# Full 512-token matmuls in the convolution, the FFN and the S5 tap loop of a two-layer encoder trunk

## The chip, the cores and the metric

The kernel runs on the 8 cores of one Trainium2 chip, one batch element on each core; the cores share no data. The metric is device time in microseconds (us) of the slowest core, lower is better. A trace is one profiled execution, read on its slowest core (core 5).

## The reference, cut to what matters

```python
# x (8, 4096, 1024); two layers; each: mixer, cross-attention (256 memory tokens), SwiGLU FFN
def conformer_conv(a, g, ...):               # even layer, one half of its mixer
    h = a * sigmoid(g)                       # 512 channels
    h = causal depthwise conv, 31 taps (h) + conv_b
    return silu(layernorm(h, ln_g, ln_b))
def s5_layer(u, ...):                        # odd layer's mixer, 512 channels
    # groups of 16 channels, 64 complex diagonal states per group
    x_t = A x_{t-1} + B u_t ;  y_t = Re(C x_t) + d_skip * u_t
# odd mixer: u = rmsnorm(x) @ o_w_in ; o = gelu(y) @ o_w_out ; x += o[:1024] * sigmoid(o[1024:])
def swiglu(xn, wg, wu, wd):                  # 1024 -> 2816 -> 1024
    return (silu(xn @ wg) * (xn @ wu)) @ wd
```

## The kernel before

The 4096 tokens of a core are done in 8 tiles of 512 tokens (`tile`, line 687), one after the other. Inside a tile everything lies channel-major in SBUF: 128 channels on the partitions, the 512 tokens along the free dimension (`xT`, `xn`, `bigbf`, `bigf`). A tile goes through six stages in order: `l0_mixer`, `cross_attn(0)`, `ffn(0)`, `l1_mixer`, `cross_attn(1)`, `ffn(1)`. Nearly every step is done for two halves of 256 tokens (`h` in `HS`, columns `CS[h]`), so that one half's norm or evacuation runs beside the other half's matmuls. The order on each engine is the order in which the Python emits the instructions. `Sched` (line 43) adds a semaphore wait wherever a buffer is read or rewritten; there is no planner. Buffers are followed per half (`hb_xn[h]`, `hb_bb[h]` and so on).

Every instruction is recorded in a helper, so the profile's lines are those of helpers: L183 is every matmul (`mm`), L187 a transpose, L197 every ScalarE activation, L200 tensor_tensor, L209 scalar_tensor_tensor, L212 a copy or cast, L215 a reciprocal, L224 a DMA. Products are told apart by their tiles: `ps<-xn,ring` is a matmul of the normalized activations with a weight slab, `ps<-hbuf,ring` the convolution, `ps<-bigbf,ring` an FFN down projection, an output projection or, with 64 columns, an S5 product, `ps<-bigbf,ktap` the S5 taps.

Weights stream from HBM for every tile into a ring of three SBUF slabs (`ring`, `load_slab` line 242). The fp32 weights go over POOL's queue and are cast on the way; the bf16 slabs (`scr_diag`, `scr_s5`) go over SP's queue. A load waits for the last matmul that reads the slab three loads earlier. PSUM has 8 banks, taken in turn (`bank`, line 232).

The places that the change and the prediction touch:

- Convolution (from line 826): each of 4 channel blocks `fc` is 31 matmuls, a diagonal weight per tap and `hbuf` shifted by one token per tap, summed in one bank. It is done per half: 4 x 2 x 31 = 248 matmuls of 256 columns for a tile. An Identity activation adds the bias. Then the LayerNorm sums over channels with `ones_f` matmuls of fp32 (first of `bf`, then of its squares).
- FFN (from line 924): six slabs `s` hold gate and up weights for 4, 4, 4, 4, 4 and 2 hidden blocks `hc`. For each half and each `hc`: 8 matmuls for gate, 8 for up, a Silu by ScalarE into `scr`, a product by VectorE. Then three down slabs with 3, 3 and 2 output blocks `dc`; for each half and `dc`: 22 matmuls and a residual add (`resid_add`).
- S5 (from line 970): first stage, 4 slabs of 64 matmuls whose moving operand is `u3[cc][:, :, s]`, 64 tokens at a step of 8; VectorE then runs the scan over the 64 blocks of 8 tokens and ScalarE writes the block states `xs_re`, `xs_im` into `bigbf`. Second stage, for each of four channel blocks `cc` a PSUM bank viewed as `o3[p, n, l]` (n 64 blocks, l 8 tokens): first the tap loop at line 1058, 8 matmuls over `tau`, 512, 448, ... down to 64 columns, then at line 1061 for each token place `l` 8 matmuls of 64 columns whose moving operand is contiguous (`xs`) and whose output `o3[:, :, l]` has a step of 8. The next load, `o_w_out`, takes the slab that `cc` = 1 used.

Of the kernel before, what the change touches and what calls it, by code (L numbers as in the profile page):

```python
# [8 lines left out]
AF = mybir.ActivationFunctionType  # L9
ALU = mybir.AluOpType  # L10
# [6 lines left out]
HC = 22  # L17
# [150 lines left out]
class KB:  # L168
# [513 lines left out]
    def scr_next(self):  # L682
        i = self.scr_rr % 8
        self.scr_rr = i + 1
        return self.scr[:].rearrange("p a b -> p (a b)")[:, i * 256:(i + 1) * 256], self.hb_scr[i]

    def tile(self, ti):
        t0 = ti * T
        HS = (0, 1)
        xtok = self.bigf[:].rearrange("p a b -> p (a b)").rearrange("p (t d) -> p t d", t=4)  # L690
        allbf = [b for h in HS for b in self.hb_bf[h]]
        tokb = lambda tb: [self.hb_bf[h][k] for h in HS for k in (2 * tb, 2 * tb + 1)]
        self.dma("sp", xtok, self.x_d[t0:t0 + T, :].rearrange("(t p) d -> p t d", p=128), [], allbf)
        for h in HS:
            for dc in range(8):
                pb, bpb = self.bank()
                for k in range(2):
                    tb = 2 * h + k
                    self.tr(pb[:, k * 128:(k + 1) * 128], xtok[:, tb, dc * 128:(dc + 1) * 128], tokb(tb), [bpb])
                dst = self.xT[:, dc, h * 256:(h + 1) * 256]  # L700
                if dc % 2 == 0:
                    self.act(dst, pb[:, 0:256], AF.Copy, [bpb], [self.hb_xT[h][dc]])
                else:
                    self.cp(dst, pb[:, 0:256], [bpb], [self.hb_xT[h][dc]])
        for ph in self.phases:
            if ph == "l0mix":
                self.l0_mixer(ti)
            elif ph == "l1mix":
                self.l1_mixer(ti)
            elif ph in ("ca0", "ca1"):  # L710
                self.cross_attn(int(ph[2]))
            elif ph in ("ffn0", "ffn1"):
                self.ffn(int(ph[3]))
        otok = xtok
        for tb in range(4):
            h = tb // 2
            cs = slice(tb * 128, (tb + 1) * 128)
            banks = []
            sm = self.small
            ssq = sm[:, 32 + 2 * (tb % 2):34 + 2 * (tb % 2)]  # L720
            bss = self.hb_small[h][4 + tb % 2]
            for half in range(2):
                pb, bpb = self.bank()
                for j in range(4):
                    dc = half * 4 + j
                    self.tr(pb[:, j * 128:(j + 1) * 128], self.xT[:, dc, cs], [self.hb_xT[h][dc]], [bpb])
                banks.append((pb, bpb))
                if self.final_norm:
                    s_ = self.scr[:, (self.scr_rr // 2) % 4, :]
                    k0 = ((self.scr_rr // 2) % 4) * 2  # L730
                    self.scr_rr = (k0 + 2) % 8
                    bs_ = [self.hb_scr[k0], self.hb_scr[k0 + 1]]
                    self.act(s_, pb, AF.Square, [bpb], bs_ + [bss], accum=ssq[:, half:half + 1])
            if self.final_norm:
                rs = sm[:, 36 + (tb % 2):37 + (tb % 2)]
                brs = self.hb_small[h][6 + tb % 2]
                self.tt(rs, ssq[:, 0:1], ssq[:, 1:2], ALU.add, [bss], [brs])
                self.act(rs, rs, AF.Sqrt, [brs, self.b_const], [brs], bias=self.epsb[:], scale=1.0 / D)
                self.recip(rs, rs, [brs], [brs])
                for half in range(2):  # L740
                    pb, bpb = banks[half]
                    self.stt(otok[:, tb, half * 512:(half + 1) * 512], pb, rs, self.fg[:, half * 512:(half + 1) * 512],
                             ALU.mult, ALU.mult, [bpb, brs, self.b_const],
                             [self.hb_bf[0][2 * tb + half], self.hb_bf[1][2 * tb + half]])
            else:
                for half in range(2):
                    pb, bpb = banks[half]
                    self.cp(otok[:, tb, half * 512:(half + 1) * 512], pb, [bpb],
                            [self.hb_bf[0][2 * tb + half], self.hb_bf[1][2 * tb + half]])
        self.dma("sp", self.out_d[t0:t0 + T, :].rearrange("(t p) d -> p t d", p=128), otok, allbf, [self.b_out])  # L750
# [11 lines left out]
    def l0_mixer(self, ti):  # L762
        p = self.p
        bb, bf = self.bigbf, self.bigf
        HS = (0, 1)
# [60 lines left out]
        for half in range(2):  # L826
            dg, bdg = self.load_slab(self.diag_d[half].rearrange("p (a b) -> p a b", b=128), 62, 128, q="sp",
                                     R=[self.b_diag])
            for h in HS:
                bbf = self.hb_bf[h]  # L830
                for f2 in range(2):
                    fc = half * 2 + f2
                    base = f2 * 31
                    pb, bpb = self.bank()
                    Rh = [bdg, self.hb_h[fc][0], self.hb_h[fc][1]] if h == 0 else [bdg, self.hb_h[fc][1], self.hb_h[fc][2]]
                    for k in range(31):
                        self.mm(pb[:, 0:256], dg[:, base + k, :], self.hbuf[:, fc, h * 256 + k:h * 256 + k + 256],
                                k == 0, k == 30, Rh, [bpb])
                    self.act(bf[:, 4 + fc, CS[h]], pb[:, 0:256], AF.Identity, [bpb, self.b_const], [bbf[4 + fc]],
                             bias=self.gv[:, G_CB + fc:G_CB + fc + 1], scale=1.0)  # L840
                    if h == 1:
                        self.cp(self.hbuf[:, fc, 0:30], self.hbuf[:, fc, 512:542], [self.hb_h[fc][2]], [self.hb_h[fc][0]])
        for h in HS:
            bbb, bbf = self.hb_bb[h], self.hb_bf[h]
            pm, bpm = self.bank()
# [78 lines left out]
    def ffn(self, li):  # L924
# [6 lines left out]
        for s in range(6):  # L931
# [6 lines left out]
            for k, wname in enumerate(("ffn_w_gate", "ffn_w_up")):  # L938
                src = p[wname][li][:, c0:c0 + nh * 128].rearrange("(c p) f -> p c f", p=128)
                self.dma("pool", slot[:, :, k * 512:k * 512 + nh * 128], src, [], [bsl])  # L940
            for h in HS:
                bbb, bxn = self.hb_bb[h], self.hb_xn[h]
                for j in range(nh):
                    hc = s * 4 + j
                    pg, bpg = self.bank()
                    for dc in range(8):
                        self.mm(pg[:, 0:256], slot[:, dc, j * 128:(j + 1) * 128], self.xn[:, dc, CS[h]], dc == 0, dc == 7,
                                [bsl, bxn[dc]], [bpg])
                    pu, bpu = self.bank()
                    for dc in range(8):  # L950
                        self.mm(pu[:, 0:256], slot[:, dc, 512 + j * 128:512 + (j + 1) * 128], self.xn[:, dc, CS[h]],
                                dc == 0, dc == 7, [bsl, bxn[dc]], [bpu])
                    s_, bs_ = self.scr_next()
                    self.act(s_, pg[:, 0:256], AF.Silu, [bpg], [bs_])
                    self.tt(bb[:, hc, CS[h]], s_, pu[:, 0:256], ALU.mult, [bs_, bpu], [bbb[hc]])
        for s in range(3):
            ndc = 3 if s < 2 else 2
            d0 = s * 3
            wd, bwd = self.load_w(p["ffn_w_down"][li], d0 * 128, ndc * 128)
            for h in HS:  # L960
                bbb = self.hb_bb[h]
                for j in range(ndc):
                    dc = d0 + j
                    pb, bpb = self.bank()
                    for hc in range(HC):
                        self.mm(pb[:, 0:256], wd[:, hc, j * 128:(j + 1) * 128], bb[:, hc, CS[h]], hc == 0, hc == HC - 1,
                                [bwd, bbb[hc]], [bpb])
                    self.resid_add(h, dc, pb, bpb)

    def l1_mixer(self, ti):  # L970
        p = self.p
# [81 lines left out]
        for cc in range(4):  # L1053
# [1 line left out]
                                     .rearrange("p (a b) -> p a b", b=128), 64, 128, q="sp", R=[self.b_s5d])  # L1055
            o3 = py[cc][0].rearrange("p (n l) -> p n l", l=8)
            bo = py[cc][1]
            for tau in range(8):
                self.mm(o3[:, :, tau:8], kt[:, cc * 8 + tau, :], u3[cc][:, :, 0:8 - tau], tau == 0, False,
                        [bkt] + both(self.hb_bb, cc), [bo])  # L1060
            for l in range(8):
                for jj in range(4):
                    q = cc * 4 + jj
                    for part in range(2):
                        xs = xs_re if part == 0 else xs_im
                        bx = bxr if part == 0 else bxi
                        last = (l == 7 and jj == 3 and part == 1)
                        self.mm(o3[:, :, l], sw[:, (l * 2 + part) * 4 + jj, :], xs[:, q * 64:(q + 1) * 64], False, last,
                                [bsw] + bx, [bo])
        for h in HS:  # L1070
            for cc in range(4):
                s_, bs_ = self.scr_next()
# [50 lines left out]
```

How the kernel before makes its waits and increments, by code:

```python
                def body(h):  # L139
                    for item in stream:
                        if item[0] == "wait":
                            h.wait_ge(sems[item[1]], item[2])
                        elif item[0] == "op":
                            item[1](h).then_inc(sems[("e", ename)], 1)
                        else:
                            item[1](h).then_inc(sems[item[2]], 16)
```

## Time and profile before

| | us |
|---|---|
| three runs | 5680.85, 5811.62 (median), 6199.03 |
| the profiled execution, device time | 5692.68 |
| its span, first to last instruction, core 5 | 5691.1 |
| spans of the eight cores | 5638.6 to 5691.1 |
| PE matmul busy | 4465.7 (78%) |
| VectorE busy | 2149.8 (38%) |
| ScalarE busy | 1441.0 (25%) |
| DMA engines, mean share | about half |
| mean granted TensorE clock, core 5 | 0.861 of 2.4 GHz |

The span begins with a prologue of some 580 us (weight tables); the eight tiles follow at some 640 us each. Matmuls overlap in the pipeline, so the length of one in the trace (273 ns at the median for 256 columns) is not what it costs in a row of them; that is read from the starts, or from a run of many. The granted clock is either 1.2 or 2.4 GHz and changes within a stage.

### The profile page before, as it was taken

Reading aid. Unit: us, or ns where it says so; the run is one execution under the profiler, and the core shown is the slowest. Engines: PE = TensorE matmul, PEld = TensorE weight load, DVE = VectorE, ACT = ScalarE, POOL = GpSimd, SP = SyncE. Lnnn points to the kernel's source line nnn. Section 1 sums busy time; section 2 is a strip of 40 time slices with the busy share of each in tenths; the row PEclk is TensorE's granted clock in tenths of the full one; section 3 lists DMA queues with packets and bytes.
Section 4 is the critical chain, followed back from the end, with each engine's and each line's share of the span. In section 5 each row is a group of like instructions: output and inputs, shape, how many; then the busy total and the mean of one; then the engine's idle time right before and its main releaser. Section 6 shows DMA issues by size and latency. Waiting matters only on the chain.

```text
span 5691.1 us, 97146 instructions; the slowest of 8 cores (5638.6 to 5691.1 us)
## 1 busy us (share of the span) xinstructions
PE 4465.7 (78%) x35912; PEld 3649.7 (64%) x35912; DVE 2149.8 (38%) x4591; ACT 1441.0 (25%) x3370; POOL 298.1 (5%) x320
## 2 busy tenths in 40 slices
PE   0343698878979798878979788878979798978978
PEld 0133577666767577666868567666768577766857
DVE  2334243424343243424343243424343343424252
ACT  0111331323221331323221331323221331323122
POOL 0000000000000000000000000000000000000000
PEclk9766797988979897988979897888979797888979
DMA  4202657774867457774867557774778467665766
GB/s 65 39 32 74 132 79 172 110 144 75 130 160 111 117 80 172 110 138 80 130 160 111 118 78 170 113 144 75 130 163 120 106 90 177 105 134 85 144 139 108
DMA packets 467883, 657.75 MB, mean 116 GB/s; under 512 B 29890, under 2 KB 378690, under 8 KB 456930
## 3 DMA queue, kind: packets, MB, share of 16 engines
q0 software_dynamic: 410560, 427.84, 50.5%
q1 hardware_dynamic: 56866, 223.69, 11.1%
q8 instruction: 303, 4.96, 0.3%
q14 instruction: 154, 1.26, 0.1%
HBM read 1041.69 MB, written 37.62 MB: 190 GB/s over the span
## 4 chain that ended last, share of the span: by engine, by line
PE 65%; DMA 14%; DVE 10%; issue 6%; ACT 4%; DVEq 0%; ACTq 0%; SPq 0%; POOLq 0%; POOL 0%
PE ps L183 63%; DMA ring<-ffn_w_down 5%; DVE aux L215 3%; DVE s5t L200 3%; DMA ring<-o_w_out 2%; PE ps L187 2%; DMA ring<-ffn_w_gate 2%; ACT L197 1%; DMA bigf<-x 1%; ACT bigbf L197 1%; DMA out<-bigf 1%; DVE bigbf L204 1%; DMA ring<-ffn_w_up 1%; DVE bigbf L200 1%; DVE scr L200 1%
## 5 line engine op out<-in xcount | busy, mean ns | idle before, releaser
L183 PE MATMUL ps<-xn,ring 128*128 128x256 bf16 x15488 | 1893.7, 285 | 62.4 <-DVE hbuf L200 31.5
L183 PEld LDWEIGHTS ps<-xn,ring 128*128 128x128 bf16 x15488 | 1564.7, 101 | 386.6 <-issue 149.0
L183 PE MATMUL ps<-bigbf,ring 128*128 128x256 bf16 (+1 forms) x13824 | 1482.5, 278 | 254.3 <-ACT bigbf L197 148.9
L183 PEld LDWEIGHTS ps<-bigbf,ring 128*128 128x128 bf16 x13824 | 1337.0, 108 | 396.1 <-issue 267.9
L197 ACT ACTIVATE scr<-ps 128x256 f32<-128x256 f32 (+1 forms) x992 | 398.5, 405 | 1433.9 <-PE ps L183 1083.2
L200 DVE TENSOR_TENSOR bigbf<-scr,ps 128x256 bf16<-128x256 f32 x704 | 295.3, 421 | 894.7 <-PE ps L183 894.5
L200 DVE TENSOR_TENSOR xT<-xT,ps 128x256 f32<-128x256 f32 x640 | 259.4, 419 | 666.0 <-PE ps L183 649.0
L197 ACT ACT_TABLE_LOAD x204 | 261.7, 1283 | 646.0 <-PE ps L183 303.0
L187 PE MATMUL ps<-ident,bigf 128*128 128x128 f32 x280 | 56.2, 389 | 422.4 <-DMA bigf<-x 268.5
L197 ACT ACTIVATE sq<-xT 128x256 bf16<-128x256 f32 x768 | 260.0, 406 | 380.7 <-DVE xT L200 379.9
L197 ACT ACTIVATE bigbf<-ps 128x256 bf16<-128x256 f32 (+1 forms) x544 | 211.5, 396 | 502.2 <-PE ps L183 355.1
L187 PEld LDWEIGHTS ps<-ident,bigf 128*128 128x128 f32 x280 | 52.7, 211 | 425.4 <-issue 425.4
L209 DVE SCALAR_TENSOR_TENSOR xn<-xT,gv,rstd 128x256 bf16<-128x256 f32 x768 | 312.5, 478 | 10.1
L215 DVE RECIPROCAL aux<-ps 128x256 f32<-128x256 f32 x128 | 223.8, 1748 | 215.2 <-PE ps L183 215.0
L183 PE MATMUL ps<-sq,ones_bf 128*128 128x256 bf16 x784 | 180.9, 293 | 131.5 <-ACT sq L197 113.7
L183 PE MATMUL ps<-hbuf,ring 128*128 128x256 bf16 x1984 | 232.7, 282 | 0.0
L215 DVE RECIPROCAL rstd<-rstd 128x256 f32<-128x256 f32 x98 | 171.4, 1749 | 150.5 <-ACT rstd L197 150.5
L183 PEld LDWEIGHTS ps<-sq,ones_bf 128*128 128x128 bf16 x784 | 76.9, 98 | 230.5 <-issue 222.5
L183 PEld LDWEIGHTS ps<-hbuf,ring 128*128 128x128 bf16 x1984 | 199.5, 101 | 31.5
L224 POOL DMA_DIRECT2D ring<-ffn_w_gate x96 | 84.0, 875 | 1249.6 <-PE ps L183 1249.5
L197 ACT ACTIVATE bigbf<-s5t 64x64 bf16<-64x64 f32 (+1 forms) x80 | 32.9, 412 | 451.4 <-DVE s5t L200 360.3
L224 POOL DMA_DIRECT2D ring<-ffn_w_up x96 | 83.9, 874 | 1028.6 <-DMA ring<-ffn_w_gate 1028.6
(147 smaller groups left out, 2496.1 us busy)
## 6 DMA issues: line engine op xcount, KB each, us to landing
ring<-scr_s SPq DMA_DIRECT2D x64, 2048.0 KB, 8.5
ring<-ffn_w_gate POOLq DMA_DIRECT2D x80, 1024.0 KB, 10.4
ring<-ffn_w_up POOLq DMA_DIRECT2D x80, 1024.0 KB, 10.0
ring<-ffn_w_down POOLq DMA_DIRECT2D x32, 2112.0 KB, 19.8
ring<-e_w_in POOLq DMA_DIRECT2D x16, 2048.0 KB, 15.7
ring<-ca_wq POOLq DMA_DIRECT2D x16, 2048.0 KB, 19.1
ring<-ca_wo POOLq DMA_DIRECT2D x16, 2048.0 KB, 22.2
ring<-scr_diag SPq DMA_DIRECT2D x16, 1984.0 KB, 12.0
```

Of the source, the lines that this page charges most:

```text
L183: self.S.op("pe", lambda h: h.matmul(out, lhsT, rhs, start=start, stop=stop), reads=R, writes=W)
L187: self.S.op("pe", lambda h: h.transpose(out, in_, ident[:]), reads=list(R) + [self.b_const], writes=W)
L197: self.S.op("act", lambda h: h.activation(out, in_, func, **kw), reads=R, writes=W)
L200: self.S.op(eng, lambda h: h.tensor_tensor(out, a, b, op), reads=R, writes=W)
L204: self.S.op(eng, lambda h: h.tensor_scalar(out, a, s1, s2, op0), reads=R, writes=W)
L209: self.S.op(eng, lambda h: h.scalar_tensor_tensor(out, in0, scalar, in1, op0, op1), reads=R, writes=W)
L215: self.S.op("dve", lambda h: h.reciprocal(out, in_), reads=R, writes=W)
L224: self.S.dma(q, lambda h: h.dma_start(out=out, in_=in_), reads=R, writes=W)
```

## The change

In three places the halves are joined; nothing else is edited.

- Convolution: the loop over halves goes; each `fc` is 31 matmuls of 512 columns, one Identity activation of 512 columns, one copy of the history. A tile has 124 matmuls in place of 248.
- FFN gate and up: slab 0 stays per half; slabs 1 to 5 (18 hidden blocks) run 512 columns, with one Silu and one product of 512 columns per block, and a helper `scr_full` that hands out a 512-wide scratch. Down: slabs 0 and 1 (6 blocks) run 512 columns with one residual add of 512 columns; slab 2 stays per half.
- S5 second stage: the eight wide tap matmuls per `cc` are replaced by 36 of 64 columns. They are done inside the loop over `l`: for each `l` the taps `tau` = 0 to `l`, with `u3[cc][:, :, l - tau]` (a step of 8 tokens) moving and `o3[:, :, l]` as output, then the 8 state matmuls of that `l`. For each `l` an own accumulation starts and stops.

```diff
+    def scr_full(self):
+        i0 = ((self.scr_rr + 1) // 2 * 2) % 8
+        self.scr_rr = (i0 + 2) % 8
+        return self.scr[:, i0 // 2, :], [self.hb_scr[i0], self.hb_scr[i0 + 1]]
...
-            for h in HS:
-                bbf = self.hb_bf[h]
-                for f2 in range(2):
...
-                    for k in range(31):
-                        self.mm(pb[:, 0:256], dg[:, base + k, :], self.hbuf[:, fc, h * 256 + k:h * 256 + k + 256],
-                                k == 0, k == 30, Rh, [bpb])
+            for f2 in range(2):
...
+                for k in range(31):
+                    self.mm(pb, dg[:, base + k, :], self.hbuf[:, fc, k:k + 512], k == 0, k == 30,
+                            [bdg] + self.hb_h[fc], [bpb])
+                self.act(bf[:, 4 + fc, :], pb, AF.Identity, [bpb, self.b_const], [self.hb_bf[0][4 + fc], self.hb_bf[1][4 + fc]],
+                         bias=self.gv[:, G_CB + fc:G_CB + fc + 1], scale=1.0)
...
+            if s == 0:
...
+            else:
                 for j in range(nh):
                     hc = s * 4 + j
                     pg, bpg = self.bank()
                     for dc in range(8):
-                        self.mm(pg[:, 0:256], slot[:, dc, j * 128:(j + 1) * 128], self.xn[:, dc, CS[h]], dc == 0, dc == 7,
-                                [bsl, bxn[dc]], [bpg])
+                        self.mm(pg, slot[:, dc, j * 128:(j + 1) * 128], self.xn[:, dc, :], dc == 0, dc == 7,
+                                [bsl, self.hb_xn[0][dc], self.hb_xn[1][dc]], [bpg])
...
+                    s_, bs_ = self.scr_full()
+                    self.act(s_, pg, AF.Silu, [bpg], bs_)
+                    self.tt(bb[:, hc, :], s_, pu, ALU.mult, bs_ + [bpu], [self.hb_bb[0][hc], self.hb_bb[1][hc]])
...
+            if s == 2:
...
+            else:
                 for j in range(ndc):
                     dc = d0 + j
                     pb, bpb = self.bank()
                     for hc in range(HC):
-                        self.mm(pb[:, 0:256], wd[:, hc, j * 128:(j + 1) * 128], bb[:, hc, CS[h]], hc == 0, hc == HC - 1,
-                                [bwd, bbb[hc]], [bpb])
-                    self.resid_add(h, dc, pb, bpb)
+                        self.mm(pb, wd[:, hc, j * 128:(j + 1) * 128], bb[:, hc, :], hc == 0, hc == HC - 1,
+                                [bwd, self.hb_bb[0][hc], self.hb_bb[1][hc]], [bpb])
...
-            for tau in range(8):
-                self.mm(o3[:, :, tau:8], kt[:, cc * 8 + tau, :], u3[cc][:, :, 0:8 - tau], tau == 0, False,
-                        [bkt] + both(self.hb_bb, cc), [bo])
             for l in range(8):
+                for tau in range(l + 1):
+                    self.mm(o3[:, :, l], kt[:, cc * 8 + tau, :], u3[cc][:, :, l - tau], tau == 0, False,
+                            [bkt] + both(self.hb_bb, cc), [bo])
                 for jj in range(4):
...
-                        last = (l == 7 and jj == 3 and part == 1)
-                        self.mm(o3[:, :, l], sw[:, (l * 2 + part) * 4 + jj, :], xs[:, q * 64:(q + 1) * 64], False, last,
-                                [bsw] + bx, [bo])
+                        self.mm(o3[:, :, l], sw[:, (l * 2 + part) * 4 + jj, :], xs[:, q * 64:(q + 1) * 64], False,
+                                (jj == 3 and part == 1), [bsw] + bx, [bo])
```

## Rows read from the trace of the kernel before

**Rows 1.** The profile's page: the chain that ended last, share of the span by engine.

```profile
PE 65%; DMA 14%; DVE 10%; issue 6%; ACT 4%; DVEq 0%; ACTq 0%; SPq 0%; POOLq 0%; POOL 0%
```

**Rows 2.** Timeline of PE: start, length (us), tiles, shape, count [idle before <- releaser].

```profile
3184.32 3.62 PE L183 MATMUL ps<-ring,xn 128*128 128x512 bf16 x16
3436.89 38.59 PE L183 MATMUL ps<-bigbf,ring 128*128 128x256 bf16 x352 [1.96 <-DMA ring<-ffn_w_down]
```

**Rows 3.** Windows: stretch, its length, busy us by engine, PEclk, DMA share, GB/s.

```profile
3436.90:3475.40 38.50, 38.50 (x353) 34.51 (x354) 6.32 (x15) 3.33 (x8) 1.03 (x2) 1.00 0.92 169
3491.60:3495.60 4.00, 4.00 (x37) 4.00 (x36) 0.54 (x2) 0.65 (x3) 0.00 (x0) 1.00 0.76 262
3499.60:3521.00 21.40, 21.40 (x187) 21.40 (x186) 0.55 (x1) 0.00 (x0) 0.00 (x0) 0.50 0.83 274
3542.49:3546.50 4.01, 4.01 (x39) 4.01 (x40) 0.00 (x0) 0.00 (x0) 0.00 (x0) 0.50 0.00 0
3549.99:3563.40 13.41, 13.41 (x210) 12.25 (x208) 0.96 (x2) 2.17 (x4) 1.64 (x2) 1.00 0.91 244
3571.00:3577.00 6.00, 6.00 (x36) 4.51 (x36) 2.03 (x5) 2.49 (x5) 0.00 (x0) 0.61 1.11 205
```

**Rows 4.** Groups by form: busy us, mean ns of one | idle before.

```profile
L183 PE MATMUL ps<-ring,xn 128*128 128x512 bf16 x320 | 72.0, 379 | 0.0
...
L183 PEld LDWEIGHTS ps<-ring,xn 128*128 128x128 bf16 x320 | 31.3, 98 | 33.9
L197 ACT ACTIVATE scr<-ps 128x512 f32<-128x512 f32 x96 | 57.1, 595 | 357.8 <-DVE xT L200 296.4 <-PE ps L187 47.1 <-PE ps L183 10.7
```

**Rows 5.** Chain of waits in one FFN: start, length, what.

```profile
3383.49 18.37 DMA ring<-ffn_w_gate
...
3417.58 19.07 DMA ring<-ffn_w_down
```

**Rows 6.** Timeline where the convolution's LayerNorm begins, one tile.

```profile
3256.38 1.89 PE L183 MATMUL ps<-bigf,ones_f 128*128 128x256 f32 x8
3256.64 0.47 ACT L197 ACTIVATE bigf<-ps,gv 128x256 f32<-128x256 f32 x1 [2.92 <-PE ps L183]
3257.01 1.32 ACT L197 ACTIVATE scr<-bigf 128x256 f32<-128x256 f32 x4
...
3258.10 1.89 PE L183 MATMUL ps<-scr,ones_f 128*128 128x256 f32 x8
```

**Rows 7.** Timeline of the S5 layer in the fifth tile.

```profile
3491.42 29.86 PE L183 MATMUL ps<-bigbf,ring 128*128 128x64 bf16 x256
...
3521.09 2.31 PE L183 MATMUL ps<-bigbf,ktap 128*128 128x512 bf16 x8
...
3542.49 6.47 PE L183 MATMUL ps<-bigbf,ring 128*128 128x64 bf16 x63 [3.53 <-ACT bigbf L197]
3548.77 1.41 PE L183 MATMUL ps<-bigbf,ktap 128*128 128x512 bf16 x8
3549.99 3.76 PE L183 MATMUL ps<-bigbf,ring 128*128 128x64 bf16 x64
...
3554.30 0.75 POOL L224 DMA_DIRECT2D ring<-o_w_out  x1 [101.40 <-PE ps L183]
...
3559.74 3.73 PE L183 MATMUL ps<-bigbf,ring 128*128 128x64 bf16 x64
...
3570.74 16.54 PE L183 MATMUL ps<-bigbf,ring 128*128 128x256 bf16 x128 [7.27 <-DMA ring<-o_w_out]
```

**Rows 8.** The same two points in the first and the last tile (of eight).

```profile
980.67 5.71 PE L183 MATMUL ps<-bigbf,ring 128*128 128x64 bf16 x63 [3.53 <-ACT bigbf L197]
...
1009.43 15.51 PE L183 MATMUL ps<-bigbf,ring 128*128 128x256 bf16 x128 [8.69 <-DMA ring<-o_w_out]
...
5443.92 6.37 PE L183 MATMUL ps<-bigbf,ring 128*128 128x64 bf16 x63 [3.53 <-ACT bigbf L197]
...
5470.54 15.56 PE L183 MATMUL ps<-bigbf,ring 128*128 128x256 bf16 x128 [5.88 <-DMA ring<-o_w_out]
```

More of the change, by code:

```diff
@@ L828, in l0_mixer @@
                                      R=[self.b_diag])
-            for h in HS:
-                bbf = self.hb_bf[h]
-                for f2 in range(2):
[L832 to L835, printed above, removed]
-                    for k in range(31):
-                        self.mm(pb[:, 0:256], dg[:, base + k, :], self.hbuf[:, fc, h * 256 + k:h * 256 + k + 256],
-                                k == 0, k == 30, Rh, [bpb])
[L839 to L842, printed above, removed]
+            for f2 in range(2):
+                fc = half * 2 + f2
+                base = f2 * 31
+                pb, bpb = self.bank()
+                for k in range(31):
[3 more added lines that the diff above has]
+                         bias=self.gv[:, G_CB + fc:G_CB + fc + 1], scale=1.0)
+                self.cp(self.hbuf[:, fc, 0:30], self.hbuf[:, fc, 512:542], [self.hb_h[fc][2]], [self.hb_h[fc][0]])
         for h in HS:
@@ L940, in ffn @@
                 self.dma("pool", slot[:, :, k * 512:k * 512 + nh * 128], src, [], [bsl])
-            for h in HS:
-                bbb, bxn = self.hb_bb[h], self.hb_xn[h]
+            if s == 0:
+                for h in HS:
+                    bbb, bxn = self.hb_bb[h], self.hb_xn[h]
+                    for j in range(nh):
+                        hc = s * 4 + j
+                        pg, bpg = self.bank()
+                        for dc in range(8):
+                            self.mm(pg[:, 0:256], slot[:, dc, j * 128:(j + 1) * 128], self.xn[:, dc, CS[h]], dc == 0, dc == 7,
+                                    [bsl, bxn[dc]], [bpg])
+                        pu, bpu = self.bank()
+                        for dc in range(8):
+                            self.mm(pu[:, 0:256], slot[:, dc, 512 + j * 128:512 + (j + 1) * 128], self.xn[:, dc, CS[h]],
+                                    dc == 0, dc == 7, [bsl, bxn[dc]], [bpu])
+                        s_, bs_ = self.scr_next()
+                        self.act(s_, pg[:, 0:256], AF.Silu, [bpg], [bs_])
+                        self.tt(bb[:, hc, CS[h]], s_, pu[:, 0:256], ALU.mult, [bs_, bpu], [bbb[hc]])
+            else:
                 for j in range(nh):
@@ L946, in ffn @@
                     for dc in range(8):
-                        self.mm(pg[:, 0:256], slot[:, dc, j * 128:(j + 1) * 128], self.xn[:, dc, CS[h]], dc == 0, dc == 7,
-                                [bsl, bxn[dc]], [bpg])
+                        self.mm(pg, slot[:, dc, j * 128:(j + 1) * 128], self.xn[:, dc, :], dc == 0, dc == 7,
+                                [bsl, self.hb_xn[0][dc], self.hb_xn[1][dc]], [bpg])
                     pu, bpu = self.bank()
                     for dc in range(8):
[L951 to L955, printed above, removed]
+                        self.mm(pu, slot[:, dc, 512 + j * 128:512 + (j + 1) * 128], self.xn[:, dc, :], dc == 0, dc == 7,
+                                [bsl, self.hb_xn[0][dc], self.hb_xn[1][dc]], [bpu])
+                    s_, bs_ = self.scr_full()
+                    self.act(s_, pg, AF.Silu, [bpg], bs_)
+                    self.tt(bb[:, hc, :], s_, pu, ALU.mult, bs_ + [bpu], [self.hb_bb[0][hc], self.hb_bb[1][hc]])
         for s in range(3):
@@ L959, in ffn @@
             wd, bwd = self.load_w(p["ffn_w_down"][li], d0 * 128, ndc * 128)
-            for h in HS:
-                bbb = self.hb_bb[h]
+            if s == 2:
+                for h in HS:
+                    bbb = self.hb_bb[h]
+                    for j in range(ndc):
+                        dc = d0 + j
+                        pb, bpb = self.bank()
+                        for hc in range(HC):
+                            self.mm(pb[:, 0:256], wd[:, hc, j * 128:(j + 1) * 128], bb[:, hc, CS[h]], hc == 0, hc == HC - 1,
+                                    [bwd, bbb[hc]], [bpb])
+                        self.resid_add(h, dc, pb, bpb)
+            else:
                 for j in range(ndc):
@@ L965, in ffn @@
                     for hc in range(HC):
-                        self.mm(pb[:, 0:256], wd[:, hc, j * 128:(j + 1) * 128], bb[:, hc, CS[h]], hc == 0, hc == HC - 1,
-                                [bwd, bbb[hc]], [bpb])
-                    self.resid_add(h, dc, pb, bpb)
+                        self.mm(pb, wd[:, hc, j * 128:(j + 1) * 128], bb[:, hc, :], hc == 0, hc == HC - 1,
+                                [bwd, self.hb_bb[0][hc], self.hb_bb[1][hc]], [bpb])
+                    bx = [self.hb_xT[0][dc], self.hb_xT[1][dc]]
+                    self.tt(self.xT[:, dc, :], self.xT[:, dc, :], pb, ALU.add, bx + [bpb], bx)
     def l1_mixer(self, ti):
```

## The prediction

> **What bounds the kernel now.** First the page's chain: 65% of the span is PE, 14% transfers, 10% VectorE [rows 1]. The stages follow each other on PE, so what PE needs for a matmul in a long run decides what a wider one is worth. That is read from the timeline of PE, in runs of many with no wait inside.
>
> 256 columns: 352 matmuls in 38.59 us, the last one's own 0.27 taken off, are 38.32 / 351 = 109.2 ns from start to start [rows 2], at a granted clock of 1.00 [rows 3]. 256 columns at 2.4 GHz are 106.7 ns, so 2.5 ns is all that is not columns. 512 columns occur too: 16 in 3.62 us [rows 2], the last one's 0.379 [rows 4] taken off, 3.24 / 15 = 216.0 ns. A joined pair saves 2 x 109.2 - 216.0 = 2.4 ns. That is the first thing to see: the weight loads (98 ns each [rows 4]) already run under the matmuls.
>
> 64 columns: the timeline of the S5 layer holds two kinds [rows 7]. The first stage reads `u3[:, :, s]`, one token of every eight: 256 in 29.86 us, (29.86 - 0.27) / 255 = 116.0 ns. It is not the clock that does it: windows at 1.00 and at 0.50 hold the same rate, 37 in 4.00 us and 187 in 21.40, of which two or three are only finishing [rows 3]. The state products of the second stage read contiguous `xs` and write with a step of eight: 64 in 3.76 us, 3.49 / 63 = 55.4 ns at 1.00, and about 4.01 / 38 = 106 ns at 0.50 [rows 3, 7]. So a strided moving operand costs twice a contiguous one at the fast clock, and nothing extra worth naming at the slow one.
>
> The clock: the first stage begins at 1.00, drops to 0.50 while it runs and stays there; the state products begin at 0.50, run without a gap, and are at 1.00 when those of `cc` = 1 begin [rows 3, 7].
>
> What ends the S5 layer: `o_w_out` is issued when `cc` = 1 ends (3554.30), and PE idles 7.27 us for it [rows 7]. From the start of the 63 state products (A) to the first `o_w_out` matmul (B) are 28.76 us in the first tile, 28.25 in the fifth, 26.62 in the last [rows 7, 8]; the eight lie about 27.2.
>
> **The change part by part.** All sums are against the profiled execution, 5692.7 us (span 5691.1 and 1.6 around it). The median shown, 5811.62, is 2.1% above it and the lowest run, 5680.85, 0.2% below; I take the profiled one as the undisturbed kernel.
>
> Convolution and FFN. Pairs joined per tile: convolution 124; FFN 2 x (18 x 16 + 6 x 22) = 840. At 2.4 ns that is 2.3 us a tile, 18.5 us over eight. The FFN's part is 16.1 us of it, but its chain runs partly through slab loads (18.37 and 19.07 us pieces [rows 5]), and a PE that is 1% faster there waits longer for them. I take half, 8 us, and the convolution's 2.4; bounds 2 and 18.5.
>
> Evacuations. A 512-wide Silu takes 0.595 us [rows 4], and PE spends 16 x 0.216 = 3.5 us on its block; eight banks, two per block, leave several blocks of room. The product of the last block is read by the 22nd matmul of the first down group, 21 x 0.216 = 4.5 us on. Both are hidden; if that cover were gone, some 1.3 us in each FFN, 21 us in all. The joined residual adds lie under the next slab's matmuls. After the convolution the last Identity is now 512 wide, and the `ones_f` product of the first half waits for it. Today it ends at 3257.11 and the squares start at 3257.01 [rows 6]; about 0.2 us more of ScalarE puts squares and LayerNorm 0.3 us later, 2.4 us in all (bounds 0 and 6).
>
> S5. Per `cc` 36 taps of 64 columns with a strided moving operand replace eight that took 1.22 us (3548.77 to 3549.99). What does such a tap cost? The nearest row is the first stage: same operand, same width, 116 ns; I take it. Below: 55.4 ns, as a contiguous one. Above: 1.22 / 8 = 153 ns, the mean of the old taps, which are as wide or wider. The 36 cost 36 x 0.116 = 4.18 us, 2.96 more than before. For `cc` = 0 it is worse: its eight old taps (2.31 us at 3521.09) ran in the shadow of VectorE's scan. Now only the tap of `l` = 0 stands ahead of the first state product; the other 35 (4.06 us) come after the wait.
>
> The Trainium skill (SBUF — State Buffer, section "Door 1: The DMA port swizzle") speaks against these taps: SBUF is read in 16-byte lines, and each access that crosses to a new line pays. A step of eight bf16 is 16 bytes, so every element has its own line; the 116 against 55.4 ns agrees, and by the rule, which has no size, the sum is the one below. It also says that any non-contiguous PSUM pattern slows matmuls significantly; the state products write with such a step at 55.4 ns, so the trace does not bear that half out, and by it the taps would stand nearer the upper bound.
>
> Where that goes: to the end of `cc` = 1 the path grows by 4.06 + 2.96 = 7.0 us, and the `o_w_out` load, issued there, moves by as much. To the end of `cc` = 3 PE has 4.06 + 3 x 2.96 = 12.9 us more; the old idle of 7.27 absorbs it, less about 1 us for the last block's add and Gelu that this idle covered: 6.7. So if the clock goes up as it does now, B is 7.0 us later per tile, 56 us in all.
>
> But the clock may not. The taps are the kind of matmul under which the clock fell in the first stage, they are now a third of the stream, and the wide ones are gone. If the whole stage stays at 0.50, each `cc` after the first needs 64 x (0.106 - 0.055) = 3.2 us more and `cc` = 0 some 0.7: to the end of `cc` = 3 12.9 + 0.7 + 9.7 = 23.3, less the slack of 6.2, 17.1 us per tile, 137 us in all. Neither end is like the rows: the stream is a mixture of the two. I take the middle, 12.1 us a tile, 97 us.
>
> PE no longer idles before `o_w_out`. Today that idle leaves 0.61 of the clock for the next 6 us, and 128 matmuls take 16.54 us [rows 3, 7] where 128 x 0.109 are 14.0. Up to 2.5 us a tile come back if PE arrives at the fast clock; with the middle above I take 1, 8 us in all (bounds 0 and 20).
>
> The later slab releases (`ca_wq` after `cc` = 2, `ca_wo` after `cc` = 3) move with PE, and their readers move as far; no cost.
>
> Sum: 5692.7 - 10.4 + 2.4 + 97 - 8 = **5774 us**, 1.4% longer.
>
> **The rivals.** *Slow through and through*: the S5 second stage holds 1.2 GHz, 5692.7 + 137 - 10.4 + 2.4 = 5822. For it: the first stage never recovers. Against: the state products alone did. It decides from 14 us a tile on.
>
> *Fast*: the clock rises as before, 5692.7 + 56 - 18.5 + 2.4 - 20 = 5713. For it: PE has no gaps. Against: the wide taps are gone.
>
> *Not slower*: the reads of a strided tap hide under the weight loads of its neighbours, since strided and contiguous now alternate, and a tap costs 55.4 ns. To the end of `cc` = 1: 71 x 0.0554 - 1.22 = 2.7 us a tile, 22 in all; 5692.7 + 22 - 18.5 + 2.4 = 5699. It turns at 71 p = 1.22 + 2.3, p = 50 ns. Against: one kind alone held 116 whatever the clock, and at `l` = 7 eight strided ones follow each other.
>
> *Faster*: a joined pair saves a whole weight load, 98 ns: 964 x 8 x 0.098 = 756 us, about 5025. It needs 27 ns a pair to make 2%. Against: between 109.2 and 106.7 there is no room. The Trainium skill (TensorE: Matmul & The Clock Gate, "Back-to-back issue gap") gives a sustained 131 ns at 512 columns; by an estimate from that page a pair would save 87 ns, 0.67 ms; the 216.0 of this trace disagrees.
>
> **How the numbers follow.** Forecast (clock mixed, 5740 to 5806) 0.50; slow 0.22; fast 0.16; not slower 0.05; faster 0.05; something slower yet 0.02. 2%, about what a measurement of this kernel can tell from no change, ends at 5692.7 x 1.02 = 5807. Within: 0.50 + 0.16 + 0.05 = 0.71; slower 0.24; faster 0.05. The range goes from the fast case to the slow one with some of the tap's upper bound: 5705 to 5840. The forecast's own is 5740 to 5806.
>
> **What would show it.** Joined pairs at 216 ns. Strided taps at 116 ns whatever the clock; at 55 the S5 step is wrong. A to B 34 to 45 us, with the idle before `o_w_out` near 1 us and the bound at the end of `cc` = 3; 30 would mean hidden taps. The granted clock from A to B: near 0.5 for the slow case, near 0.9 for the fast, between for the forecast. The FFN's waits for slabs slightly longer. Wrong altogether would be a convolution shorter than 26 us for 124 matmuls, or a new PE wait inside the FFN.

## The result

The changed kernel takes 1.0025 times the time of the kernel before (95% interval 1.0016 to 1.0035): some 14 us slower, where 81 us slower (1.4%) was forecast. The time of the profiled execution is 5706.4 us, its span 5704.8 us on core 2. In that execution's last tile cores 2 and 3 show a mean granted clock of 0.78 over the last 250 us, where the other six show 0.93; so all means below are over the first seven tiles of all eight cores.

The page of the changed kernel, the line that answers to [rows 1]:

```profile
PE 68%; DMA 11%; DVE 10%; issue 6%; ACT 4%; DVEq 0%; ACTq 0%; SPq 0%; POOL 0%; POOLq 0%
```

Transfers gave 3 points of the chain to PE. The groups of PE's waits say which transfer (columns: us in total, times, longest); first the kernel before, then the changed one:

```profile
PE ps L187 <- DMA bigf<-x: 268.5, 8, 96.1
...
PE ps L183 <- DMA ring<-o_w_out: 56.8, 8, 8.7
PE ps L183 <- DMA ring<-ffn_w_down: 36.1, 13, 5.9
```

```profile
PE ps L187 <- DMA bigf<-x: 266.2, 8, 96.6
...
PE ps L183 <- DMA ring<-ffn_w_down: 23.5, 16, 4.3
```

The wait for `o_w_out`, once a tile, is gone from the list. The wait for the FFN's down slabs differs between cores by more than between the two kernels (slab waits of 3.8 to 47.4 us an execution before, 1.1 to 33.8 changed), so these two rows alone say nothing of the change. The largest wait, for the tokens `x` of the next tile, is nearly the same in both. The timeline of PE through the S5 layer of the fifth tile shows what took its place (compare [rows 7]):

```profile
3465.22 29.86 PE L183 MATMUL ps<-bigbf,ring 128*128 128x64 bf16 x256
3494.90 0.29 PE L183 MATMUL ps<-bigbf,ktap 128*128 128x64 bf16 x1
...
3516.29 0.91 PE L183 MATMUL ps<-bigbf,ring 128*128 128x64 bf16 x7 [3.53 <-ACT bigbf L197]
...
3518.02 0.57 PE L183 MATMUL ps<-bigbf,ktap 128*128 128x64 bf16 x3
3518.41 0.96 PE L183 MATMUL ps<-bigbf,ring 128*128 128x64 bf16 x8
3519.18 0.63 PE L183 MATMUL ps<-bigbf,ktap 128*128 128x64 bf16 x4
3519.63 0.63 PE L183 MATMUL ps<-bigbf,ring 128*128 128x64 bf16 x8
...
3546.20 1.10 PE L183 MATMUL ps<-bigbf,ktap 128*128 128x64 bf16 x8
3547.11 0.63 PE L183 MATMUL ps<-bigbf,ring 128*128 128x64 bf16 x8
3549.64 15.82 PE L183 MATMUL ps<-bigbf,ring 128*128 128x256 bf16 x128 [1.90 <-ACT bigbf L197]
```

One tap runs ahead of the scan's wait, the other 143 between the state products. Eight taps take from 3546.20 to 3547.11, 114 ns each; eight state products are through in 0.63 us with the finishing of the last. From the first state product to the first `o_w_out` matmul are 33.35 us (28.25 in [rows 7]), and the end of the last block now sets it: PE waits 1.90 us for that block's last Gelu and no longer for `o_w_out`. The windows of the same stretch (stretch, length, busy us of PE, PEld, DVE, ACT and POOL, PEclk, DMA share, GB/s), to be read against [rows 3]:

```profile
3473.00:3494.00 21.00, 21.00 (x184) 21.00 (x182) 0.00 (x0) 0.00 (x0) 0.00 (x0) 0.50 0.84 308
3516.29:3519.00 2.71, 2.71 (x27) 2.71 (x28) 0.00 (x0) 0.00 (x0) 0.00 (x0) 0.50 0.03 6
3521.00:3547.50 26.50, 26.50 (x350) 26.50 (x347) 1.44 (x3) 2.53 (x4) 1.64 (x2) 1.00 0.74 161
3549.70:3555.70 6.00, 6.00 (x41) 4.72 (x42) 2.32 (x7) 3.52 (x7) 0.00 (x0) 0.72 1.10 201
```

The first stage, all strided, still runs at 1.2 GHz to its end. The mixed stream goes to 2.4 GHz inside the first block and stays there for the other 26.5 us; in all 56 tiles (seven on each of eight cores) the clock, once up, is 1.00 until the last state product ends. The `o_w_out` products begin at 0.72 in place of 0.61.

In the FFN, the down projection (132 joined pairs and 88 matmuls of 256 columns) takes 38.26 us where [rows 2] have 38.59, 2.5 ns a pair:

```profile
3410.67 38.26 PE L183 MATMUL ps<-bigbf,ring 128*128 128x512 bf16 x217 [1.81 <-DMA ring<-ffn_w_down]
```

(Three of its 220 records are missing from the trace.)

Stage by stage, in us a tile, taken from the starts of the stages' matmuls in the traces. "S5, states" goes from the first state product that waits for `xs_im` to the first `o_w_out` matmul:

| stage | before | changed | S5 only | FFN only | FFN split | taps contiguous | taps twice | taps hoisted |
|---|---|---|---|---|---|---|---|---|
| convolution | 28.85 | 28.40 | 28.84 | 28.87 | 28.85 | 28.39 | 28.41 | 28.41 |
| LayerNorm to the end of the first cross-attention | 89.10 | 89.71 | 89.08 | 89.13 | 89.04 | 89.63 | 89.68 | 89.67 |
| both FFNs | 253.84 | 249.75 | 254.21 | 251.64 | 254.00 | 251.17 | 252.08 | 252.06 |
| S5, states | 27.34 | 33.42 | 33.21 | 27.43 | 27.15 | 29.82 | 49.45 | 26.94 |
| `o_w_out` to the next norm | 17.34 | 15.86 | 15.79 | 17.39 | 17.33 | 17.25 | 15.93 | 17.52 |
| whole tile | 634.09 | 634.78 | 639.10 | 631.93 | 633.90 | 633.58 | 653.04 | 631.92 |

The first two columns are the result: S5 loses 6.1 us a tile, the `o_w_out` products give back 1.5, the FFNs 4.1, the convolution 0.45, which the stages behind it lose again. What is left, 0.7 us a tile, is 6 us over eight tiles; the ratio of many runs says 14 (9 to 20). One execution of each does not carry more, and the 4.1 us of the FFNs are more than the other kernels with the same FFN show (below).

### The profile page after: what moved, and what is told of

Same layout as the page of the kernel before. It is cut to its first block, busy times and chain, and to the rows that moved or that the text cites. A ratio compares the mean times of both kernels' runs of the same rounds, so it can differ in the third digit from the quotient of the medians.

```text
span 5704.8 us, 80402 instructions; the slowest of 8 cores (5647.3 to 5704.8 us)
## 1 busy us (share of the span) xinstructions
PE 4516.1 (79%) x28910; PEld 2981.4 (52%) x29096; DVE 2090.8 (37%) x4207; ACT 1382.8 (24%) x3050; POOL 298.2 (5%) x320
## 4 chain that ended last, share of the span: by engine, by line
PE 68%; DMA 11%; DVE 10%; issue 6%; ACT 4%; DVEq 0%; ACTq 0%; SPq 0%; POOL 0%; POOLq 0%
PE ps L183 66%; DMA ring<-ffn_w_down 5%; DVE s5t L200 3%; DVE aux L215 3%; PE ps L187 2%; DMA ring<-ffn_w_gate 1%; ACT L197 1%; ACT bigbf L197 1%; DMA bigf<-x 1%; DMA out<-bigf 1%; DVE bigbf L204 1%; DVE bigbf L200 1%; DMA ring<-e_w_in 1%; DVE s5t L212 1%; DVE scr L200 0%
## 5 line engine op out<-in xcount | busy, mean ns | idle before, releaser
L183 PE MATMUL ps<-xn,ring 128*128 128x256 bf16 (+1 forms) x10784 | 1885.0, 335 | 63.3 <-DVE hbuf L200 31.5
L183 PE MATMUL ps<-bigbf,ring 128*128 128x256 bf16 (+2 forms) x11664 | 1508.2, 296 | 217.0 <-ACT bigbf L197 175.3
L183 PEld LDWEIGHTS ps<-xn,ring 128*128 128x128 bf16 x10880 | 1114.4, 103 | 825.6 <-issue 188.1
L183 PEld LDWEIGHTS ps<-bigbf,ring 128*128 128x128 bf16 x11712 | 1145.6, 109 | 564.3 <-issue 260.1
L197 ACT ACTIVATE scr<-ps 128x512 f32<-128x512 f32 (+1 forms) x704 | 348.6, 500 | 1454.2 <-PE ps L183 1105.1
L200 DVE TENSOR_TENSOR bigbf<-scr,ps 128x512 bf16<-128x512 f32 (+1 forms) x416 | 250.9, 605 | 937.9 <-PE ps L183 937.8
L200 DVE TENSOR_TENSOR xT<-xT,ps 128x256 f32<-128x256 f32 (+1 forms) x544 | 244.6, 466 | 660.1 <-PE ps L183 642.0
L209 DVE SCALAR_TENSOR_TENSOR xn<-xT,gv,rstd 128x256 bf16<-128x256 f32 x768 | 312.5, 478 | 10.1
L183 PE MATMUL ps<-hbuf,ring 128*128 128x512 bf16 x968 | 224.6, 392 | 2.6 <-issue 1.8
L183 PE MATMUL ps<-bigbf,ktap 128*128 128x64 bf16 x1152 | 178.5, 295 | 0.0
L183 PEld LDWEIGHTS ps<-hbuf,ring 128*128 128x128 bf16 x992 | 99.4, 101 | 126.1 <-issue 17.1
```

The lines of the kernel that those rows point to most:

```text
L183: self.S.op("pe", lambda h: h.matmul(out, lhsT, rhs, start=start, stop=stop), reads=R, writes=W)
L197: self.S.op("act", lambda h: h.activation(out, in_, func, **kw), reads=R, writes=W)
L200: self.S.op(eng, lambda h: h.tensor_tensor(out, a, b, op), reads=R, writes=W)
L209: self.S.op(eng, lambda h: h.scalar_tensor_tensor(out, in0, scalar, in1, op0, op1), reads=R, writes=W)
```

## The experiments

The theory after the result: each strided tap costs 116 ns and the clock recovers, so the S5 step costs about 50 us; the wide matmuls of convolution and FFN gain 2.4 ns a pair. The rivals: the S5 step is hidden and costs nothing; the wide matmuls gain nothing, because of slab loads; the gain is one of evacuations and order and not of width; the tap's price is not its strided read.

### The S5 part alone

The kernel before, with the new tap loop:

```diff
-            for tau in range(8):
-                self.mm(o3[:, :, tau:8], kt[:, cc * 8 + tau, :], u3[cc][:, :, 0:8 - tau], tau == 0, False, ...
             for l in range(8):
+                for tau in range(l + 1):
+                    self.mm(o3[:, :, l], kt[:, cc * 8 + tau, :], u3[cc][:, :, l - tau], tau == 0, False, ...
...
```

> The kernel before with the S5 tap loop of the change alone. Theory (the S5 step costs its strided taps, at 116 ns, and the clock recovers in the first block of 64 state products as before): from the first state product to o_w_out 33 to 34 us a tile in place of 27.2, ratio to before 1.008 to 1.010 (some 50 us). Rival 1 (the S5 step is hidden behind the o_w_out load and costs nothing): ratio 1.000 to 1.002. Rival 2 (the clock stays at 1.2 GHz without the wide matmuls elsewhere): 44 us, ratio 1.02 and more.

Measured: 1.0083 (1.0043 to 1.0124), 47 us slower; 33.21 us of S5 states in place of 27.34. The theory holds: the S5 step is paid on the path, and the clock recovers without wide matmuls elsewhere. The first rival's 1.000 to 1.002 lies below the interval, the second's 44 us far off.

### Convolution and FFN alone

The changed kernel with the S5 loop of before (the diff above, reversed).

> The change without its S5 part: convolution and FFN at 512 columns, S5 as before. Theory (2.4 ns for each of 964 joined pairs a tile, 18.5 us, and somewhat shorter waits for FFN slabs): ratio 0.994 to 0.997 (18 to 35 us faster). Rival 1 (nothing is gained where the slab loads set the pace): 0.998 to 1.001. Rival 2 (all of the measured difference of the two kernels is noise of their loads, none of either part): 1.000 to 1.002.

Measured: 0.9956 (0.9931 to 0.9981), 25 us faster. So the change has two effects that each can be told from nothing, of opposite signs; 1.0083 x 0.9956 = 1.0039 agrees with the 1.0025 of both, within the intervals. On cores 0 to 3 of its profiled execution the two FFNs take 252.0 us a tile and the S5 states 27.3.

### The FFN alone, and the FFN with split matmuls

The first is the kernel before with the whole FFN part of the change. The second has the same order and the same 512-wide Silu, product and residual add, but every product again as two runs of 256-column matmuls:

```diff
-                    for dc in range(8):
-                        self.mm(pg, slot[:, dc, j * 128:(j + 1) * 128], self.xn[:, dc, :], dc == 0, dc == 7, ...
+                    for hh, dc in ((x, y) for x in HS for y in range(8)):
+                        self.mm(pg[:, CS[hh]], slot[:, dc, j * 128:(j + 1) * 128], self.xn[:, dc, CS[hh]], dc == 0, dc == 7, ...
```

> The kernel before with the FFN part of the change alone. Theory: 840 pairs a tile at 2.4 ns are 16 us, with shorter slab waits up to 30: ratio 0.995 to 0.997, and the two FFN stages of a tile 2 to 4 us shorter together. Rival (the loads give it back): 0.999 to 1.001.

> The FFN part of the change alone, with its joined order, its 512-wide Silu, product and residual add, but each product again as two runs of 256-column matmuls in the two halves of the bank. Theory (what is gained is the matmul's 2.4 ns a pair): no gain, ratio 0.999 to 1.001. Rival (the gain comes from fewer and wider evacuations or from the order of the slab's blocks): the same as with the FFN part alone, 0.995 to 0.997.

Measured: for the FFN alone there is no interval; its profiled execution took 5677.1 us, and its two FFNs 251.64 us a tile, 2.2 less than before. Split: ratio 1.000 (0.9962 to 1.0039), FFNs 254.00 us. So the 2.2 us are the matmul's width; 840 pairs at 2.4 ns are 2.0. Wider evacuations and the joined order by themselves are worth nothing here. And in these two runs the loads do not take it back: PE's waits for FFN slabs in a whole execution, mean of the cores, are 24.0 us before, 25.4 with the wide FFN and 24.1 with the split one. These waits scatter: 27.9 us with the S5 part alone, whose FFN is that of before. The changed kernel's own execution has only 15.2 us of them; in the three other kernels of the table with the same FFN and convolution the FFNs take 251.2 to 252.1 us, so the other 2 of its 4.1 us are a matter of that execution. One kernel goes the other way: with `o_w_out` loaded early (the last of the experiments) the same FFNs take 253.2 us and the slab waits are 36.3 us, so there the loads do take back most of the gain.

### Taps that read contiguous tokens

In the changed kernel the taps read 64 neighbouring tokens in place of every eighth, so that their sums are over other tokens:

```diff
-                    self.mm(o3[:, :, l], kt[:, cc * 8 + tau, :], u3[cc][:, :, l - tau], tau == 0, False, ...
+                    self.mm(o3[:, :, l], kt[:, cc * 8 + tau, :], bb[:, cc, (l - tau) * 64:(l - tau + 1) * 64], tau == 0, False, ...
```

> The changed kernel with another moving operand for the 36 narrow taps of a block: 64 contiguous tokens in place of every eighth one (so the taps' sums are of the wrong tokens). Theory (a tap's 116 ns is its strided read): taps at 55 to 56 ns at 2.4 GHz; PE needs some 8.5 us less in a tile, PE waits for o_w_out again, first state product to o_w_out about 30 us; ratio to before 0.998 to 1.001. Rival 1 (it is the alternation of weights, the start of a group or the strided output that costs): taps stay near 116 ns, 33.4 us, ratio 1.002 to 1.003. Rival 2 (it is a clock effect): taps at 107 and 55 ns with the granted clock.

Measured, timeline of PE in the S5 states:

```profile
3555.53 0.64 PE L183 MATMUL ps<-bigbf,ring 128*128 128x64 bf16 x8
3555.98 0.64 PE L183 MATMUL ps<-bigbf,ktap 128*128 128x64 bf16 x8
3556.43 0.64 PE L183 MATMUL ps<-bigbf,ring 128*128 128x64 bf16 x8
...
3571.92 16.02 PE L183 MATMUL ps<-bigbf,ring 128*128 128x256 bf16 x128 [3.69 <-DMA ring<-o_w_out]
```

Eight taps now take 0.45 us, as eight state products do: 56 ns. The weights, the strided output and the groups are the same, so the other 60 ns are the strided read. S5 states take 29.82 us; PE saves 7.2 us before the last block ends, of which 3.6 show, since the wait for `o_w_out` is back (3.69 us in the row, 5.1 in the mean). There is no interval for this kernel; its profiled execution took 5688.9 us.

### Every tap twice

```diff
+                    self.mm(o3[:, :, l], kt[:, cc * 8 + tau, :], u3[cc][:, :, l - tau], False, False, ...
```

behind each tap, so that its sum counts twice.

> The changed kernel with every narrow tap issued twice (the taps' sum is counted twice). Theory (a tap costs 116 ns, and the clock, once up, holds in the mixed stream): 144 more taps are 16.7 us a tile, first state product to o_w_out about 50 us, granted clock from there near 0.9, ratio to before some 1.026. Rival (the clock falls when strided taps prevail, what the forecast had feared at half weight): granted clock near 0.5, the 255 state products at 106 ns, some 60 us and more, ratio 1.04.

Measured: 1.0261 (1.0159 to 1.0364), S5 states 49.45 us, 16.0 more than the changed kernel; 144 x 0.116 are 16.7, of which 0.1 lies ahead of the first state product. One window over the states of one tile, columns as above:

```profile
3633.60:3680.00 46.40, 46.40 (x532) 46.39 (x529) 1.44 (x3) 2.53 (x4) 1.64 (x2) 0.98 0.60 124
```

The 0.98 holds the end of the rise; from 3636 on the granted clock is 1.00 to the end of the window, with 36 x 2 strided taps to 64 state products, and the other tiles show the same. The rival, which was the forecast's fear, falls.

### Wide taps, hoisted, and the load that sets the end

Two kernels build on the wide convolution and FFN with the eight wide taps of before. In the first the taps of all four blocks stand ahead of the scan's wait:

```diff
+        for cc in range(4):
+            o3 = py[cc][0].rearrange("p (n l) -> p n l", l=8)
+            for tau in range(8):
+                self.mm(o3[:, :, tau:8], kt[:, cc * 8 + tau, :], u3[cc][:, :, 0:8 - tau], tau == 0, False, ...
         for cc in range(4):
             sw, bsw = self.load_slab(...
```

In the second, besides, `o_w_out` has its own place and is loaded before the scan:

```diff
+        wo1 = self.xn[:].rearrange("p a b -> p (a b)").rearrange("p (k f) -> p k f", k=4)
+        wo2 = bb[:, 12:20, :].rearrange("p a b -> p (a b)").rearrange("p (k f) -> p k f", k=4)
...
+        self.dma("pool", wo1, wsrc[:, :, 0:1024], [], bw1)
+        self.dma("pool", wo2, wsrc[:, :, 1024:2048], [], bw2)
...
-        wo, bwo = self.load_slab(p["o_w_out"][0].rearrange("(c p) f -> p c f", p=128), 4, 2048)
```

> Convolution and FFN at 512 columns as in the change; S5 with the eight wide taps of before, but those of all four blocks ahead of the wait for the scan. Theory (o_w_out, loaded after the second block, sets the end): only that block's 1.22 us come off the path, and the rest of the 3.7 us that PE saves goes into the wait for o_w_out; first state product to o_w_out about 26 us; ratio 0.993 to 0.996. Rival (PE sets the end): 3.7 us a tile, 23.5 us, ratio 0.990 to 0.992.

> The kernel with the wide convolution and FFN and the taps ahead of the scan, and o_w_out loaded into two SBUF tiles that are idle by then (xn and part of bigbf) before the scan, in place of a slab of the ring. Theory (the wait for o_w_out, 7 us a tile, is the bound of this stage): the wait goes, and the last state slab, which waits for the first block, is late next; first state product to o_w_out 19 to 22 us, ratio 0.982 to 0.988. Rival (another load that now comes earlier takes the DMA engines from the state slabs): no shorter than 25 us, ratio 0.993 to 0.996.

Measured: hoisted 0.9935 (0.9869 to 1.0001), S5 states 26.94 us; by that interval it can't be told from no change, nor from the wide convolution and FFN alone (0.9956). With `o_w_out` early 0.9837 (0.9783 to 0.9891), 93 us faster than the kernel before, S5 states 20.7 us (mean of all eight tiles). Their timelines, hoisted first:

```profile
3516.46 6.76 PE L183 MATMUL ps<-bigbf,ktap 128*128 128x512 bf16 x32
...
3537.86 12.20 PE L183 MATMUL ps<-bigbf,ring 128*128 128x64 bf16 x191 [3.53 <-ACT bigbf L197]
3551.06 3.73 PE L183 MATMUL ps<-bigbf,ring 128*128 128x64 bf16 x64 [1.01 <-DMA ring<-scr_s]
3562.90 16.64 PE L183 MATMUL ps<-bigbf,ring 128*128 128x256 bf16 x128 [8.11 <-DMA ring<-o_w_out]
```

```profile
3479.57 6.61 PE L183 MATMUL ps<-bigbf,ktap 128*128 128x512 bf16 x32
...
3501.11 13.60 PE L183 MATMUL ps<-bigbf,ring 128*128 128x64 bf16 x191 [3.53 <-ACT bigbf L197]
3516.64 5.36 PE L183 MATMUL ps<-bigbf,ring 128*128 128x64 bf16 x64 [1.92 <-DMA ring<-scr_s]
3523.12 0.68 PE L183 MATMUL ps<-bigbf,xn 128*128 128x256 bf16 x4 [1.12 <-DVE scr L209]
```

PE's waits in the hoisted kernel (us in total, times, longest; core 5):

```profile
PE ps L183 <- DMA ring<-o_w_out: 56.5, 8, 8.7
...
PE ps L183 <- DMA ring<-scr_s: 17.4, 8, 3.8
```

In the hoisted kernel all 32 wide taps run in the scan's shadow, and still only 0.4 us a tile come off. The load of `o_w_out` sets the end in all 56 tiles: it is issued 10.1 us after the first state product in place of 11.0, and takes 0.6 us longer from there to its first matmul (16.9 in place of 16.3). What PE saves does not go into a longer wait for it, as was expected: the 8.11 us above are one tile, the mean is 6.6 where it was 7.3 before. It goes into waits for the state slabs (`scr_s`), 2.4 us a tile where there were none, and into 3.3 us more at 1.2 GHz (7.6 in place of 4.3) before the last state product, which ends no earlier than before (20.3 us after the first, 20.1 before).

With the load of `o_w_out` out of the way, the last state slab (`scr_s`, 1.92 us here) is late next. This version beats both kernels.

## Why the prediction was wrong

The sign was right, and so were the price of a tap and the path that it lengthens. Two steps failed, both towards too slow: the clock in the S5 states (97 us taken, 49 measured) and the halved gain of the FFN. The *fast* rival, 5713 us at a chance of 0.16, is what happened: 1.0025 x 5692.7 = 5707, and 5702 to 5713 by the interval. The time alone would hardly decide it: the *not slower* rival has 5699, with its taps hidden. That the taps are paid is shown by the S5 part alone and by the traces, not by the total, in which a loss of 47 us and a gain of 25 nearly cancel.

1. **The taps' price.** Right. 116 ns from the first stage's rows was what 114 to 118 ns of the runs are, at either clock; the contiguous taps (56 ns) show that it is the read. The Trainium skill (SBUF — State Buffer, "Door 1: The DMA port swizzle") says that each access that crosses to a new line of 16 bytes pays a penalty, and here the trace agrees (116 ns with one element in each line, 56 with eight). It also says that a non-contiguous PSUM pattern slows a matmul significantly. The prediction took the 55.4 ns of the state products as evidence against that; but no run here has the same matmul with a contiguous output, so it stays open. What the runs show is that contiguous taps with the same strided output cost 56 ns.
2. **What bounds the states.** Right: 12.9 us more for PE were worked out to the end of the last block, and the means are 20.1 to 31.9, 11.9 more. The old idle before `o_w_out` took up the rest, its wait falls from 57.7 us an execution (mean of the cores) to 0.4. The fast end, 7.0 us a tile, measured 6.1.
3. **The clock in the S5 states: the step that failed.** The prediction had two ends, 56 and 137 us, and took the middle, 97, because the stream is a mixture and the wide taps were gone. Measured are 6.1 us a tile, 49 us in all; from the first state product to `o_w_out` are 33.4 us, where 34 to 45 were to show the forecast. The clock goes up in the first block, 4.6 us after the first state product in the mean (4.3 before), and does not fall again before the last one, not even with twice the taps. The mean granted clock from the first state product to `o_w_out` is 0.93, where the prediction had near 0.9 for the fast case. The rows that were there already spoke for the fast end: in [rows 7] the contiguous state products lifted the clock alone, before any wide tap had run beside them (so in all 56 tiles of that trace), and [rows 3] show 1.00 through blocks of state products and wide taps. A middle between two ends is no mechanism; the state products were still 64 of every 100 matmuls, and the estimate should have stood by the row that it was nearest to. Why this mixture holds the clock and the first stage does not, no run here tells.
4. **The FFN's gain: the second step that failed.** The width is worth what was worked out, 2.4 ns a pair (2.0 us a tile worked out, 2.2 measured with the FFN alone). Halving it for the slab loads was wrong. The pieces of 18 and 19 us in [rows 5] are links of a chain in which PE's release of a slab is another link; a PE that is 1% faster also frees each slab earlier. That explanation is argued. Shown is that the waits hardly grew with the FFN alone (24.0 to 25.4 us an execution), which is less than they scatter between executions, and that they did grow, to 36.3, where `o_w_out` is loaded early.
5. **Convolution and LayerNorm.** The convolution saved 0.45 us a tile (0.3 worked out), the LayerNorm lost 0.1 (0.3). What was not foreseen: in every kernel with the wide convolution the first cross-attention is some 0.5 us longer (57.7 to 58.2), at a slightly lower granted clock in its last part (0.97 to 0.95). So the traces give the convolution's part of the change no net gain; no run has it alone.
6. **PE no longer idle before `o_w_out`.** 1 us a tile was taken, 1.5 measured, and the S5 part alone gives the same 1.5.

With terms 3 and 4 at their rows (49 and 18.5 us), and 12 for term 6, the prediction's own sum is 5692.7 + 49 - 18.5 + 2.4 - 12 = 5714, just above the interval's 5702 to 5713.

The rivals *slow*, *not slower* and *faster* are out: the granted clock was 1.00, a tap 116 ns, and a joined pair saved 2.5 ns and no weight load. (The 5025 of *faster* also holds the forecast's S5 terms, 97 and -8; the pairs alone would give 4937.)

## What to carry to other kernels

Before widening a matmul, take its start-to-start time from a long run: at 109.2 ns for 256 columns there were 2.5 ns to win in a pair, and the wide convolution and FFN, with 964 matmuls fewer in every tile, moved the time by under half a per cent. Look as closely at what a rewrite does to the moving operand's step and to the cover that a loop stood in: eight wide taps, one block of them in a scan's shadow, became 36 that read every eighth token, and that ate the gain. When PE idles at a fixed place in every tile, look at what is late there; the load of `o_w_out`, moved ahead, brought some 55 us beyond the hoisted taps (0.9935 to 0.9837; their traces differ by 6.3 us a tile, 50 in all), twice the 25 us of the widening. The largest such place was not touched by any kernel here: some 25 us at the start of every tile but the first, in which PE waits for `x`, whose load goes into the buffer `bigf` that the last tile's output is stored from and is issued behind that store (3149.47 and 3157.26 in the kernel before, the first transpose at 3165.38).

## What the runs showed that was not expected

- A stream of 64-column matmuls of which a third, or even half, read at a step keeps 2.4 GHz once it is up (1.00 over 26.5 us; with the taps doubled 1.00 over 44), while the first stage, strided reads alone, begins at 2.4 GHz, falls to 1.2 GHz and ends there, in all 56 tiles, although a strided matmul takes 116 ns in both.
- A stage that is made faster can cost time further on with the same instructions there: 0.5 us in the cross-attention behind the convolution, at a granted clock of 0.95 in place of 0.97.
